# Eight-core macaron decoder trunk: the down products of the feed-forward split in two parts, in the plan and in their waits

**Profile.** How to read it: one execution, slowest core, us unless ns; L and a number is a source line. 1 busy time by engine, 2 the same in 40 slices (tenths; PEclk the granted TensorE clock), 3 DMA queues, 4 the chain that set the end, 5 groups by cost and what they waited for, 6 DMA issues and landing times.

```text
span 2380.5 us, 42396 instructions; the slowest of 8 cores (2373.5 to 2380.5 us)
## 1 busy us (share of the span) xinstructions
PE 2330.0 (98%) x13592; PEld 1282.1 (54%) x13592; DVE 1363.8 (57%) x2747; ACT 767.0 (32%) x1741; POOL 762.5 (32%) x1062
## 2 busy tenths in 40 slices
PE   6999999999999999999999999999999999999997
PEld 3566666555555445566665666554454644544444
DVE  4633365877565885733346233747958478565335
ACT  4311155332145332411123111453324534232113
POOL 2200123663124663300023001325644166432111
PEclk9999999999999999999999999999999999999999
DMA  8544434444434545443434344455444455347443
GB/s 215 90 70 66 66 61 80 69 74 76 66 64 83 87 77 82 73 74 62 70 65 72 63 67 67 72 83 83 74 83 77 69 84 87 63 77 150 77 78 94
DMA packets 111574, 189.71 MB, mean 80 GB/s; under 512 B 44288, under 2 KB 78208, under 8 KB 110720
## 3 DMA queue, kind: packets, MB, share of 16 engines
q0 software_dynamic: 66640, 159.93, 42.4%
q1 hardware_dynamic: 44720, 27.08, 4.5%
HBM read 329.83 MB, written 8.39 MB: 142 GB/s over the span
## 4 chain that ended last, share of the span: by engine, by line
PE 92%; DMA 2%; issue 2%; DVE 1%; POOL 1%; ACT 1%; SPq 0%; DVEq 0%; POOLq 0%; ACTq 0%
PE PS L1099 51%; PE PS L1121 25%; PE PS L1149 5%; PE PS L1221 5%; PE PS L1158 2%; PE PS L1173 1%; DMA s_PTs<-s_Pm 1%; DMA s_X<-xT 1%; PE PS L1187 1%; POOL s_accb L1763 1%; DMA s_FW<-wgu 0%; ACT s_sqb L1303 0%; PE PS L1130 0%; POOL s_accb L1757 0%; PE PS L1199 0%
## 5 line engine op out<-in xcount | busy, mean ns | idle before, releaser
L1099 PE MATMUL PS<-s_H,s_FW 128*128 128x384 bf16 (+1 forms) x7040 | 1327.9, 348 | 3.2 <-DMA s_FW<-wgu 3.2
L1099 PEld LDWEIGHTS PS<-s_H,s_FW 128*128 128x128 bf16 x7040 | 686.4, 98 | 592.1 <-issue 9.8
L1121 PE MATMUL PS<-s_aT,s_FW 128*128 128x384 bf16 (+3 forms) x3600 | 667.3, 343 | 3.6 <-DVE s_X L1496 2.1
L1485 DVE TENSOR_TENSOR s_aT<-s_stm,PS 128x384 bf16<-128x384 f32 (+1 forms) x440 | 266.8, 607 | 502.3 <-PE PS L1099 493.1
L1121 PEld LDWEIGHTS PS<-s_aT,s_FW 128*128 128x128 bf16 x3600 | 347.9, 98 | 292.8 <-issue 11.6
L1496 DVE SCALAR_TENSOR_TENSOR s_X<-PS,s_X 128x384 f32<-128x384 f32 (+3 forms) x656 | 389.5, 598 | 183.9 <-PE PS L1121 181.5
L1284 ACT ACTIVATE s_stm<-PS 128x384 f32<-128x384 f32 (+1 forms) x242 | 123.1, 510 | 705.2 <-PE PS L1099 704.7
L1709 POOL DMA_DIRECT2D s_FW<-wdn x128 | 93.7, 732 | 536.2 <-PE PS L1099 525.1
L1704 POOL DMA_DIRECT2D s_FW<-wgu x176 | 98.9, 562 | 489.7 <-PE PS L1121 296.0
L1303 ACT ACTIVATE s_sqb<-s_X 128x768 bf16<-128x768 f32 (+2 forms) x172 | 132.2, 788 | 245.7 <-DVE s_X L1496 119.0
L1286 ACT ACTIVATE s_stm<-PS 128x512 f32<-128x512 f32 (+1 forms) x198 | 111.1, 561 | 259.4 <-PE PS L1099 249.6
(11 more groups left out here) (81 smaller groups left out, 1349.9 us busy)
## 6 DMA issues: line engine op xcount, KB each, us to landing
s_FW<-wgu POOLq DMA_DIRECT2D x176, 512.0 KB, 5.2
s_FW<-wdn POOLq DMA_DIRECT2D x64, 384.0 KB, 4.7
s_FW<-wdn POOLq DMA_DIRECT2D x64, 320.0 KB, 4.4
s_MW<-win POOLq DMA_DIRECT2D x24, 512.0 KB, 5.2
s_MW<-wout POOLq DMA_DIRECT2D x16, 512.0 KB, 5.6
s_X<-xT SPq DMA_DIRECT2D x5, 1536.0 KB, 16.2
out<-s_X SPq DMA_DIRECT2D x6, 768.0 KB, 3.9
out<-s_X SPq DMA_DIRECT2D x6, 512.0 KB, 3.5
```

Source lines behind the costliest of these rows:

```text
L1099: ins = e.matmul(fb(s)[:, 0:n], lhsT=FW[:, s.load.slot, o + k * 128:o + (k + 1) * 128], rhs=H[:, k, s.a0 * 128:s.a1 * 128], start=k == 0, ...
L1121: ins = e.matmul(fb(s)[:, 0:n], lhsT=FW[:, s.load.slot, w0 + j * 128:w0 + (j + 1) * 128], rhs=aT[:, j, l0:l0 + n], start=j == 0, stop=j == ...
L1485: e.tensor_tensor(out=aT[:, s.j, l0:l0 + n], in0=stm[:, s.slot, 0:n], in1=fb(s)[:, 0:n], op=ALU.mult).then_inc(hid_done.sem, hid_done.tick(s))
```

**Timings so far.**

| what | value |
|---|---|
| time, median of 3 runs | 2388.32 us |
| lowest and highest of the 3 | 2385.7 and 2846.75 us |
| span of the profiled execution (slowest core, core 2) | 2380.5 us |
| spans of its eight cores | 2373.5 to 2380.5 us |
| mean granted TensorE clock of the cores | 0.997 to 0.998 |
| TensorE busy with matmuls | 2330.0 us, 98% of the span |
| VectorE, ScalarE, GpSimd busy | 57%, 32%, 32% |
| gate and up matmuls (line 1099) | 7040, 1327.9 us |
| down matmuls (line 1121) | 3600, 667.3 us |
| `hidden` (line 1485) | 440, 607 ns each |

**Task.**

```python
D_MODEL = 1024; BATCH = 2; SEQ = 8192; DEPTH = 2; D_FF = 2816

def swiglu(h, w_gate, w_up, w_down):
    return (jax.nn.silu(h @ w_gate) * (h @ w_up)) @ w_down

for l in range(DEPTH):
    h = rms_norm(x, ffn1_norm[l])
    x = x + 0.5 * swiglu(h, ffn1_w_gate[l], ffn1_w_up[l], ffn1_w_down[l])
    h = rms_norm(x, mix_norm[l])
    z = h @ w_in[l]
    ...   # y: sliding-window attention, chunked spatial gating, multi-scale pooling
    x = x + y @ w_out[l]
    h = rms_norm(x, ffn2_norm[l])
    x = x + 0.5 * swiglu(h, ffn2_w_gate[l], ffn2_w_up[l], ffn2_w_down[l])
return rms_norm(x, final_norm)
```

**Change tried.** In the plan, each down product becomes two operations of TensorE: `downa`, the matmuls over all chunks but the last, which has to come after the hidden chunks 0 to G-2, and `down`, the last matmul, which has to come after `downa` and after the last hidden chunk. Both hold the same bank. In the program, the first part takes the bank and waits for the weights and for its own hidden chunks, one by one; the wait for the last chunk stands ahead of the last matmul. What the plan finds ready may stand between the two parts. The arithmetic stays the same.

```diff
@@ Plan.down
-        s = Step("down", a0=a0, a1=a1, d=d, c=q, i=t, gi=G, run=run, load=ld, up=run.hid[q, G - 1, ts[-1]])
+        s = Step("down", a0=a0, a1=a1, d=d, c=q, i=t, gi=G, run=run, load=ld)
+        s.slots = tuple(run.hid[q, j, i] for j in range(G) for i in ts)
         f = self.fbank.take(s)
         s.prevs = (f,)
-        o = self.op("pe", "down", s, t_mm(n, G), [run.hid[q, j, i].op for j in range(G) for i in ts] + [ld.op], [f, ld.old])
+        o = self.op("pe", "downa", s, t_mm(n, G - 1), [run.hid[q, j, i].op for j in range(G - 1) for i in ts] + [ld.op], [f, ld.old])
+        o = self.op("pe", "down", s, t_mm(n, 1), [o] + [run.hid[q, G - 1, i].op for i in ts], [f, ld.old])
@@ the program of TensorE
-            def down(s):
+            def down(s, j0, j1):
                 n = (s.a1 - s.a0) * 128
                 l0 = (s.a0 - s.run.b0) * 128
                 w0 = (s.d % 2) * s.gi * 128
-                ff_bank(s)
-                q.wait_ge(hid_done, s.up)
-                q.wait_ge(fw_in[s.load.slot], s.load)
-                for j in range(s.gi):
+                if j0 == 0:
+                    ff_bank(s)
+                    q.wait_ge(fw_in[s.load.slot], s.load)
+                for x in s.slots:
+                    if j0 <= x.j < j1:
+                        q.wait_ge(hid_done, x)
+                for j in range(j0, j1):
                     ins = e.matmul(fb(s)[:, 0:n], lhsT=FW[:, s.load.slot, w0 + j * 128:w0 + (j + 1) * 128],
                                    rhs=aT[:, j, l0:l0 + n], start=j == 0, stop=j == s.gi - 1)
-                ins.then_inc(down_mm.sem, down_mm.tick(s))
+                if j1 == s.gi:
+                    ins.then_inc(down_mm.sem, down_mm.tick(s))
@@ the loop over TensorE's order
+                elif what == "downa":
+                    down(s, 0, s.gi - 1)
                 elif what == "down":
-                    down(s)
+                    down(s, s.gi - 1, s.gi)
```

**Estimate beforehand.** TensorE, busy for 2330.0 of 2380.5 us, was taken to bound the kernel. From 2388.3 us only the removed 1.5 us wait was subtracted, with added waits small and the new order given no sign: about 2387 us, range 2378 to 2400.

**Outcome.** The kernel needs nearly the same time, 0.16% more.

The kernel takes 2390.7 us as the median of its runs, against 2386.0 us for the kernel before in the same comparison; the ratio is 1.0016, with a 95% interval of 1.0009 to 1.0023. So it became slower by about 3.8 us (0.0016 x 2386.0), within 2.1 to 5.5 us. The two medians are over all runs, also those in which the cores of a die show a lower granted clock and the time is some per cent longer; the ratio is of the others alone, whose medians are 2389.7 and 2385.7 us.

A forecast was written before the change was run, and what follows sets the result against it.

The forecast's parts named there:

- The bound: Whole span: TensorE is busy for 2330.0 of 2380.5 us, so changing its waits can give back at most 50.5 us.
- waits for squares: First norm: 25.7 us, half of TensorE's idle time, goes to its squares, which the change doesn't touch.
- the other 25 us: Remaining TensorE idle time: a new order of woven mixer work can cost or save some of it, direction unknown.
- The added waits: First down product of each of 32 quarters: four or five waits in place of one, mostly covered by queued matmuls.
- The step that failed: Woven mixer work: the plan made anew may change its order within 25 us of idle time; no direction seen.
- the removed wait: A down product's wait for its last hidden chunk, seen once in the span: direct gain at most 1.5 us.
- The strongest way to the other side: Mixer work between the two parts holds banks longer and doubles the 25 us of waits behind the start: 2412 us.

**Why the prediction had the wrong sign.**

The forecast was 2387 us, 1.5 us less than before, with a range of 2378 to 2400 us. The kernel takes 2390.7 us against 2386.0 us for the kernel before, a ratio of 1.0016 (1.0009 to 1.0023), so it is slower, by about 3.8 us. That the time lies inside the range is in part luck: gains and losses of the mixers offset each other, and the same plan with the first part of every down product moved back to its second took 2403.5 us, outside the range.

**The main cause.** Splitting the down product in the plan makes the list scheduler choose another order for the mixer work that is woven into the feed-forward runs. With the new order TensorE waits 2.0 us less in the first mixer, 3.2 us more in the second and 2.4 us more in the third (in the first, 4.5 us of waits from 300 to 600 us, where before had 6.5; 4.8 us of waits from 640 to 965 us, where before had 1.6; 4.5 us from 1500 to 1800 us, where before had 2.1). Most of the new waits in the second and third mixer stand ahead of attention matmuls that come to their turn before their probabilities are in place or before their bank is free. With the split in the plan of the runs of the second and third mixer alone, the kernel took 1.0035 times as long as before (1.0022 to 1.0047). With the split in the run of the first mixer alone, that mixer's stretch was 1.9 us shorter and the ratio 0.9975 (0.9943 to 1.0008).

**The bound.** The prediction said that a TensorE busy for 98% of the span leaves little to win, and that the down products hardly wait for their last hidden chunk. Both held. The one such wait, 1.5 us, is gone from the trace (it was in the first mixer, and is part of the 2.0 us saved there), and where no mixer is woven in, a stretch of 488.41 us is as long as before to the hundredth, with all its down products split. But it read the remaining idle time too simply. Of the 25.7 us of waits for squares, which it gave to the first norm, 3.5 us lie at the end of the kernel; and of the other 25 us, in which it let a new order cost or save, 9.3 us lie behind the end of the last matmul and 3.2 us are a wait for weights at the start. From 84 to 2090 us, where the mixers are, TensorE waited 10.7 us in all.

**The added waits.** The prediction feared four or five waits in place of one at the start of each quarter, and took them to be covered. In fact none was added: TensorE's program has 2655 wait instructions in both kernels, and 440 of them, one for each hidden chunk, are for the count of hidden chunks. The banks of the up products come free with the hidden step, so TensorE waited for the chunks one by one before as well. With the divided wait in the plan of before, the stretches of the second and third mixer differed from before by 0.07 and 0.40 us at most.

**The step that failed.** The prediction saw that the plan would be made anew and that its order "can cost or save some of the remaining 25 us of idle time", and then set this term to zero because it saw no direction in it. That left the 1.5 us of the removed wait as the whole sum and gave the forecast its sign. The term was the largest of all: +3.2 and +2.4 us of waits in the second and third mixer, and in the first -0.5 us beside the 1.5 us of the removed wait. Nothing in the profile that I had read gave its sign. The plans themselves, which can be made without the chip, give an estimated length, which the prediction did not use: 2380.4 us before and 2381.4 us after, which has the right sign here. It is no guide, though. With the split in the run of the first mixer alone the plan is 1.6 us longer, and the span of the median core was 1.4 us shorter; with the split in the runs of the second and third mixer the plan is 1.1 us shorter, and that span was 6.5 us longer.

**The strongest way to the other side** was said to be mixer work between the two parts that holds banks longer, for 2412 us. Waits for a free bank did rise, from 2.1 to 4.6 us. But what stands between the parts is not the main cost. With every second part moved ahead to its first, so that nothing stood between them, the second and third mixer still took 2.2 and 1.8 us more than before (3.1 and 2.4 us in the change), and the ratio was 1.0025 (1.0015 to 1.0035), with a wait of 1.6 us for a hidden chunk back in the first mixer. With every first part moved back to its second, the ratio was 1.0068 (1.0055 to 1.0081): the mixer work came to its turn about 1 us sooner and waited 7.9 us for probabilities, against 4.1 us in the change.

**What the divided wait is worth.** In the plan of before it shortens the one wait for a hidden chunk from 1.5 to 0.6 us, and gains nothing that can be measured in the whole (1.0010, 1.000 to 1.0021). In the new plan it is needed: with the whole wait ahead of the first part the ratio was 1.0038 (1.0010 to 1.0066), and one wait of 3.4 us for a hidden chunk appeared in the second run.

**What is shown and what stays open.** In the first and the third mixer the direction can be told from the order. The new one puts the products that waited in the first mixer behind 1.3 to 3.7 us more feed-forward work, and they wait no longer; it puts the products that wait in the third mixer 1.7 to 6.7 us earlier. The two runs that moved work on TensorE alone agree: about 1 us earlier made the second and third mixer 6.3 us longer together than in the change, 0.2 us later made them 1.6 us shorter. In the second mixer this is not enough: the products that wait there come no earlier than before, and the orders of VectorE, ScalarE and GpSimd are new as well. No run paired the new order of TensorE with the old orders of the others, or the other way round, so how the 3.1 us there divide between them stays open. Why the scheduler put the work of one mixer later and that of another earlier stays open too, and a new order made by other means than a split was not tried.

**What to carry to other kernels.**

When a greedy plan fixes the order of an engine that is nearly full, a change to one operation's length or dependencies is a change to the order of everything woven around it. That term should get a width of its own, here 2 to 3 us for each mixer, before a gain of 1.5 us is given a sign. Where the plan can be made without the chip, compare the two orders before forecasting: here work that had waited and stood later gained, and work that had been in time and stood earlier waited, which gives the direction in two of the three mixers. The plan's estimated length was too coarse for this. Cut the traces of before and after at instructions that both programs reach, and add up the waits by stretch: here the sums met the differences of the profiled runs to a tenth of a microsecond, where the waits of the whole span mix gains with losses. And look for the wait in the trace before removing it; one of 1.5 us in 2380 can't carry a change.

**What was not expected of the hardware.**

Stretches in which TensorE is full repeat to a few hundredths of a microsecond across cores, kernels and chips: 488.39 to 488.44 us and 93.24 us, whatever was done elsewhere. In these profiles the unrest lies in the stretches where TensorE waits for another engine or for a transfer. There the same order can differ by 1.6 us in a mixer and by 2.2 us at the start from run to run, which is as much as single stretches of the change had to show.
